# Scores of two heads as one product of 128 rows, with k turned into a block-diagonal tile

## The chip, the core and the metric

The kernel runs on one core of a Trainium2 chip. The core has five engines that work side by side and wait for one another through semaphores: TensorE (PE, matrix products; its weight loads are listed apart as PEld), VectorE (DVE), ScalarE (ACT), GpSimd (POOL) and SyncE (SP, which issues DMAs). The metric is the device time of one execution in microseconds (us).

## The reference

One sequence of 256 positions of width 1024 goes through two blocks, each of two layers, in float32.

- The first block's layer has two kinds of attention side by side, 8 heads each: **mla** (q and k of 96 values a head, made by low-rank products and a rotary part) and **moba** (q and k of 64 values a head, normed; with 256 positions it is causal attention with a bias per distance).
- The second block's layer is a gated feed-forward part, a mixer and a second feed-forward part. The mixer has three branches: **na** (8 heads of 64, a window on a grid with a bias table), **sw** (8 q heads on 2 k heads of 64, a sliding window with a sink) and **diff** (4 heads; each has two score maps of 64 values, whose softmaxes are subtracted).

```python
scores = einsum('bhrcd,bhrijd->bhrcij', qg, kg) * (d ** -0.5)        # na
scores = einsum('bkgnqd,bknjd->bkgnqj', qb, kb) * (d ** -0.5)        # sw
sc = einsum('bhtqd,bhtkd->bhtqk', qblk, k) * (d ** -0.5)             # diff
a = softmax(sc)[:, :, 0] - lam * softmax(sc)[:, :, 1]
s_own = einsum('bhqd,bhkd->bhqk', q_c, k_own) * scale + bias_own     # moba
```

Each map goes through a softmax and is multiplied by v.

## The kernel before

All weights come by DMA in pieces of 512 KB (SP, L2430), ScalarE copies each to `wh` in a shorter format and VectorE makes the rest `wl` (`raw - wh`), and TensorE runs three products for each piece of activations and weights (L498 to L502). These products fill most of the span.

Attention runs beside them. `pe`, `act` and `dve` are written as three programs that walk through the same stages; a stage's attention is a generator of `NU + 3 = 11` steps that is put into a queue `side` and moved on by `side.fill()` after each piece of weights of the products that follow (L543 and L544). So the order of each engine's work is written out, and the engines meet at semaphores only. In step `k` of `attention` (L556) TensorE transposes the probabilities of unit `k - 2`, makes the scores of unit `k` and multiplies unit `k - 3` by v. A unit is a pair of heads (or of maps) for one half of the queries, 8 units a stage. Between them VectorE masks the scores and takes the maximum, ScalarE takes the exponential and copies the transposed probabilities out of PSUM.

q and k are turned before that: `turn_heads` transposes blocks of 128 columns (two heads of 64) at TensorE, and ScalarE's `turn_heads` copies two blocks at a time from a PSUM bank to `qt`/`kt` (moba) or `qts`/`kts` (the profile's `mqt`, `mkt`). So of two heads one lies on partitions 0 to 63 and the other on 64 to 127. `half(hh)` picks the 64 partitions of a head, and a unit's scores are two products of 64 rows (L581 and L582), one for each head, into the two halves of a bank. For moba and na the pairs are `SAME_ROWS`, so both heads of a unit lie on the same 64 partitions; the units of sw and diff do too, for diff by a permuting copy of qc and kc (L1375 to L1379). mla's heads have 96 values and blocks of their own.

GpSimd makes the reciprocal roots of the norms (`rstd`, L2312), loads some vectors and the bias table of na (16 DMAs to `G`, L2390) and adds the branches. Its program is one list too. In the first layer of moba it issues the loads of `columns()`, makes the roots for q, issues the loads of `vectors()` and makes the roots for k.

Of the kernel before, what the change touches and what calls it, by code (L numbers as in the profile page):

```python
# [221 lines left out]
def half(hh):  # L222
    return slice(64 * (hh % 2), 64 * (hh % 2) + 64)
# [14 lines left out]
SAME_ROWS = ((0, 2), (1, 3), (4, 6), (5, 7))  # L238
# [8 lines left out]
def build(nc, d, out, ctx):  # L247
    def sb(name, shape, dt=F, where=ctx):
        return where.enter_context(nc.sbuf_tensor(name, shape, dt))
# [49 lines left out]
    gv = sg[:, :, :].rearrange("p t (h u) -> p (t h) u", u=256)  # L299
    b1.close()  # L300
# [19 lines left out]
    kts = [sb(f"mkt{i}", [128, 4, 256], F, mx) for i in range(2)]  # L320
# [69 lines left out]
    def moba_unit(l):  # L390
        def f(hh, t):
            nk = 128 * (t + 1)
            return {"q": qt[half(hh), hh // 2, t * 128:t * 128 + 128], "k": kt[half(hh), hh // 2, 0:nk], "nk": nk,
                    "bias": mbias[:, hh, 128 - 128 * t:256], "nscale": -0.125, "dv": 64, "o": hh, "si": hh,
                    "v": lambda k: qkv[:, k, 1024 + hh * 64:1024 + hh * 64 + 64]}
        return f
# [10 lines left out]
    def na_unit(l):  # L407
        def f(hh, t):
            return {"q": qts[0][half(hh), hh // 2, t * 128:t * 128 + 128], "k": kts[0][half(hh), hh // 2, :], "nk": 256,
                    "bias": nabh[:, hh, (2 - 2 * t) * 64:(2 - 2 * t) * 64 + 256], "nscale": -0.125,  # L410
                    "dv": 64, "o": hh, "si": hh, "v": lambda k: A[:, k, 1024 + hh * 64:1024 + hh * 64 + 64]}
        return f

    def sw_unit(l):
        def f(hh, t):
            g = hh // 4
            return {"q": qts[1][half(g), hh % 4, t * 128:t * 128 + 128], "k": kts[1][half(g), 0, :], "nk": 256,
                    "bias": cst[:, C_SW + 128 - 128 * t:C_SW + 384 - 128 * t], "nscale": -0.125, "dv": 64, "o": hh,
                    "si": hh, "sink": sk[:, l * 8 + hh:l * 8 + hh + 1],
                    "v": lambda k: B[:, k, 640 + g * 64:640 + g * 64 + 64]}  # L420
        return f

    def diff_unit(l):
        def f(hm, t):
            hh, m = hm // 2, hm % 2
            blk = 2 * (hh // 2) + m
            return {"q": qts[0][half(hh), blk, t * 128:t * 128 + 128], "k": kts[0][half(hh), blk, :], "nk": 256,
                    "bias": cst[:, C_ZERO:C_ZERO + 256], "nscale": -0.125, "dv": 128, "o": hh, "si": hm,
                    "v": lambda k: A[:, k, 1024 + hh * 128:1024 + hh * 128 + 128]}
        return f  # L430
# [6 lines left out]
    for l_ in range(NL):  # L437
        UNITS["moba", l_] = pairs(moba_unit(l_), SAME_ROWS)
        UNITS["mla", l_] = pairs(mla_unit(l_), IN_TURN)
        UNITS["na", l_] = pairs(na_unit(l_), SAME_ROWS)  # L440
        UNITS["sw", l_] = pairs(sw_unit(l_), IN_TURN)
        UNITS["diff", l_] = pairs(diff_unit(l_), IN_TURN)
# [3 lines left out]
    def pe(e):  # L446
# [396 lines left out]
    def act(e):  # L843
# [101 lines left out]
        def turn_heads(s, nblk, dst, width, old=None, scale=1.0):  # L945
            for j in range(0, nblk, 2):
                m = min(2, nblk - j)
                b = rot()
                w.wait_ge(*at("tr", s, j))
                if old:  # L950
                    w.wait_ge(*at(*old))
                ac_(dst[0:width, j:j + m, :], b[0:width, 0:m * 256].rearrange("p (c n) -> p c n", n=256),
                    scale=scale).then_inc(*up("qk", s, j))
# [98 lines left out]
        for l in range(NL):  # L1052
# [102 lines left out]
            turn_heads(("mobak", l), 4, kt, 128, scale=gp[:, 2 * l:2 * l + 1])  # L1155
# [137 lines left out]
        def mixer(s, l):  # L1293
# [27 lines left out]
            turn_heads((s, "nak"), 4, kts[0], 128, old=H[1][0])  # L1321
# [11 lines left out]
            def sw_steps():  # L1333
# [7 lines left out]
                turn_heads((s, "swk"), 1, kts[1], 128)  # L1341
# [32 lines left out]
            for i, nm in enumerate(("qc", "kc")):  # L1374
                gemm((s, nm), XT, 8, 512, scaled(*[  # L1375
                    (lambda t, i=i, z=z: A[:, t, i * 512 + z * 256:i * 512 + z * 256 + 256].rearrange(
                        "p (m b d) -> p b m d", m=2, b=2),
                     lambda ps, z=z: ps[:, z * 256:z * 256 + 256].rearrange("p (b m d) -> p b m d", b=2, m=2))
                    for z in range(2)], old=("od", "na", l, 1)))  # L1379
# [5 lines left out]
            turn_heads((s, "dfk"), 4, kts[0], 128)  # L1385
# [922 lines left out]
    def pool(e):  # L2308
# [26 lines left out]

        def columns():
# [16 lines left out]
        for l in range(NL):  # L2353
# [5 lines left out]
            if l == 0:  # L2359
# [5 lines left out]
                columns()  # L2365
            for nm in ("qb", "kb"):
# [12 lines left out]
        for l in range(NL):  # L2379
            for kind in ("f1", "mx", "f2"):  # L2380
# [4 lines left out]
                if kind == "mx":  # L2385
                    f_ = d["na_rpb_2"][l]
# [99 lines left out]
```

## Time and profile before

| | |
|---|---|
| time, median of 3 runs | 1642.59 us (1640.62 to 1644.59) |
| span of the profiled execution (first to last instruction; the page states no other time of it) | 1638.5 us |
| busy: PE, PEld | 97%, 80% |
| busy: DVE, ACT, POOL | 64%, 53%, 8% |
| mean granted TensorE clock | 0.997 |

The page gives, for one execution, the busy time of each engine, the chain of work that ended last and the costliest groups of instructions. A timeline row has the start, the duration, the engine, the line, the operation, the tile written and those read, and how many such instructions follow one another; a bracket at its end is the idle time of the engine before it, and who ended it. Products at TensorE overlap: their cost is read from one start to the next. One float32 product stands as two records with two weight loads; the products of the shorter format are one record.

### The profile page before, as it was taken

How to read it: one execution, taken by the hardware profiler on the slowest of the kernel's cores; microseconds unless marked ns; L12 is line 12 of the kernel's file. 1: busy time of each engine (PE TensorE's matmuls, PEld its weight loads, DVE VectorE, ACT ScalarE, POOL GpSimd, SP SyncE). 2: the span in 40 equal slices, each digit the busy share in tenths (PEclk: the TensorE clock that was granted, in tenths of full speed). 3: DMA queues.
4: the chain of work that ended last, by engine and by line, in shares of the span. 5: the costliest groups of instructions: out<-in, count | busy, mean ns of one | idle time of the engine just before them, and what ended most of it. 6: DMA issues, size and time to landing. Idle time of an engine off the chain costs nothing.

```text
span 1638.5 us, 21786 instructions
## 1 busy us (share of the span) xinstructions
PE 1589.8 (97%) x7796; PEld 1309.9 (80%) x7796; DVE 1049.9 (64%) x1742; ACT 863.9 (53%) x1520; POOL 128.6 (8%) x157
## 2 busy tenths in 40 slices
PE   4989999999999999999999999999999999999998
PEld 3877887788887788877788888888778887778886
DVE  6987876665656465676756556655646567675553
ACT  2676667454445555554644445444555555554442
POOL 0510021000001100021000000000200002100000
PEclk9999999999999999999999999999999999999999
DMA  9974673356555733546565556555573454665652
GB/s 341 303 240 155 194 238 117 116 185 201 177 176 166 214 122 109 162 126 204 193 202 177 185 178 205 171 190 189 159 205 111 127 155 123 216 196 179 196 180 75
DMA packets 149192, 293.27 MB, mean 179 GB/s; under 512 B 10214, under 2 KB 23316, under 8 KB 149084
## 3 DMA queue, kind: packets, MB, share of 16 engines
q1 hardware_dynamic: 143168, 276.60, 52.1%
q0 software_dynamic: 4800, 12.29, 3.2%
q10 hardware_dynamic: 1116, 2.99, 0.5%
q8 instruction: 62, 1.02, 0.2%
q14 instruction: 46, 0.38, 0.1%
HBM read 290.77 MB, written 1.06 MB: 178 GB/s over the span
## 4 chain that ended last, share of the span: by engine, by line
PE 84%; DVE 5%; DMA 5%; ACT 3%; issue 2%; POOL 1%; SPq 0%; DVEq 0%; POOLq 0%; ACTq 0%
PE pb L454 79%; PE pb L458 4%; DMA raw<-in_w_in 3%; DVE wl L1440 1%; DMA raw<-in_w_ada 1%; ACT wh L856 1%; DVE xt_l L1437 1%; POOL st L2317 0%; DVE h L1437 0%; ACT pb L856 0%; ACT xt_h L856 0%; ACT ti L856 0%; DVE mk L1440 0%; DVE st L1922 0%; ACT th L856 0%
## 5 line engine op out<-in xcount | busy, mean ns | idle before, releaser
L856 ACT ACTIVATE wh<-raw 128x1024 fp32r<-128x1024 f32 (+1 forms) x484 | 506.2, 1052 | 430.1 <-PE pb L454 398.3
L1440 DVE TENSOR_TENSOR wl<-raw,wh 128x1024 fp32r<-128x1024 f32 (+1 forms) x484 | 582.1, 1219 | 209.1 <-ACT wh L856 205.2
L454 PE MATMUL pb<-wh,xt_h 128*128 128x512 f32 (+2 forms) x1536 | 590.7, 385 | 4.9 <-issue 2.8
L454 PE MATMUL pb<-wh,xt_l 128*128 128x512 f32 (+2 forms) x1536 | 584.3, 380 | 2.0 <-DVE xt_l L1437 1.7
L454 PE MATMUL pb<-wl,xt_h 128*128 128x512 f32 (+2 forms) x1536 | 581.4, 379 | 0.0
L454 PEld LDWEIGHTS pb<-wh,xt_l 128*128 128x128 f32 x1536 | 289.7, 189 | 64.1 <-DVE xt_l L1437 10.2
L454 PEld LDWEIGHTS pb<-wh,xt_h 128*128 128x128 f32 x1536 | 290.1, 189 | 61.3 <-issue 10.6
L454 PEld LDWEIGHTS pb<-wl,xt_h 128*128 128x128 f32 x1536 | 290.3, 189 | 49.8
L2317 POOL TENSOR_TENSOR st<-st,cols 128x1 f32<-128x1 f32 (+2 forms) x56 | 57.7, 1038 | 1088.5 <-DVE st L1437 836.6
L454 PE MATMUL pb<-wh,big_h 128*128 128x512 f32 x352 | 138.7, 394 | 0.0
L454 PE MATMUL pb<-wl,big_h 128*128 128x512 f32 x352 | 138.6, 394 | 0.0
L454 PE MATMUL pb<-wh,big_l 128*128 128x512 f32 x352 | 136.7, 388 | 0.0
L454 PEld LDWEIGHTS pb<-wh,big_h 128*128 128x128 f32 x352 | 66.1, 188 | 15.1
L454 PEld LDWEIGHTS pb<-wh,big_l 128*128 128x128 f32 x352 | 66.1, 188 | 14.8
L454 PEld LDWEIGHTS pb<-wl,big_h 128*128 128x128 f32 x352 | 66.2, 188 | 13.0
L856 ACT ACTIVATE p<-p,st 128x256 f32<-128x256 f32 x96 | 48.1, 502 | 50.6 <-DVE st L1443 50.5
L1437 DVE SCALAR_TENSOR_TENSOR sgt<-ti,pb 128x512 f32<-128x512 f32 (+1 forms) x48 | 30.8, 643 | 59.5 <-ACT ti L856 59.4
L1437 DVE SCALAR_TENSOR_TENSOR hid<-pb,few,sgt 128x512 f32<-128x512 f32 (+1 forms) x48 | 33.9, 706 | 54.4 <-PE pb L454 54.4
L856 ACT ACTIVATE pt<-pb 128x512 f32<-128x512 f32 (+1 forms) x80 | 40.3, 503 | 34.7 <-PE pb L458 34.7
L454 PE MATMUL pb<-mkt,mqt 64*128 64x256 f32 x192 | 53.0, 402 | 0.0
L856 ACT ACTIVATE big_h<-pb 128x512 fp32r<-128x512 f32 x44 | 24.1, 596 | 47.9 <-PE pb L458 47.9
L2405 POOL TENSOR_TENSOR G<-G,mg 128x512 f32<-128x512 f32 x16 | 24.2, 1519 | 263.5 <-DVE mg L1437 262.9
(225 smaller groups left out, 1501.3 us busy)
## 6 DMA issues: line engine op xcount, KB each, us to landing
raw<-in_ffn_w_gu SPq DMA_DIRECT2D x176, 512.0 KB, 4.5
raw<-in_w_in SPq DMA_DIRECT2D x148, 512.0 KB, 4.3
raw<-in_ffn_w_down SPq DMA_DIRECT2D x88, 512.0 KB, 3.9
raw<-in_w_ada SPq DMA_DIRECT2D x48, 512.0 KB, 5.4
raw<-in_w_out SPq DMA_DIRECT2D x32, 512.0 KB, 4.3
raw<-in_w_branch SPq DMA_DIRECT2D x24, 512.0 KB, 3.6
raw<-in_w_in SPq DMA_DIRECT2D x8, 416.0 KB, 4.9
G<-in_na_rpb POOLq DMA_DIRECT2D x32, 96.0 KB, 8.5
```

What stands on the lines that cost most here:

```text
L454: return e.matmul(o, a, b, start=start, stop=stop)
L458: return e.transpose(o, a, ident[0:n, 0:n])
L856: return e.activation(o, a, func, **kw)
L1437: return e.scalar_tensor_tensor(out=o, in0=a, scalar=s, in1=b, op0=op0, op1=op1)
L1440: return e.tensor_tensor(o, a, b, op)
L2317: e.tensor_tensor(stat(n, "rs", *name), v, halves.to_broadcast([128, n]) if n > 1 else halves, ALU.pow).then_inc(*up("rs", *name))
L2405: e.tensor_tensor(m, m, mg[mg_at(n, n0, t)][:, :], ALU.add).then_inc(*up("mrg", g, t))
```

## The change

A stage's turned k is written into a tile that is twice as wide and filled with zeros first: of each block, the head on partitions 0 to 63 goes to columns 0 to 255, the head on partitions 64 to 127 to columns 256 to 511. One product of all 128 rows, q of both heads against that block, then gives the scores of both heads. To that end a unit's two heads are now those of one block (`IN_TURN`; for sw, whose q lies otherwise, `FOUR_APART`), qc and kc are no longer permuted, ScalarE's `turn_heads` copies each bank of k in two parts, and GpSimd fills the tiles with zeros. mla stays as it is; the tile of moba is the memory of `kt`, which mla uses too, so it is filled again in the second layer.

```diff
+def both(q, k, nk):
+    return {"q": q, "k": k.rearrange("p (j n) -> p j n", n=256)[:, :, 0:nk]}
+def upper_half(v):
+    return v[0:64, :, 0:256]
+def lower_half(v):
+    return v[64:128, :, 256:512]
-SAME_ROWS = ((0, 2), (1, 3), (4, 6), (5, 7))
+FOUR_APART = ((0, 4), (1, 5), (2, 6), (3, 7))
...
+    ktz = kt[:, :, :].rearrange("p (b z) n -> p b (z n)", z=2)
-    kts = [sb(f"mkt{i}", [128, 4, 256], F, mx) for i in range(2)]
+    kz = [sb("mkz0", [128, 4, 512], F, mx), sb("mkz1", [128, 1, 512], F, mx)]
...
-            return {"q": qts[0][half(hh), hh // 2, t * 128:t * 128 + 128], "k": kts[0][half(hh), hh // 2, :], "nk": 256,
+            return {"both": both(qts[0][:, hh // 2, t * 128:t * 128 + 128], kz[0][:, hh // 2, :], 256), "nk": 256,
...
-                    for j, u in enumerate(line[k][1]):
-                        last = mm(b[:, j * 256:j * 256 + u["nk"]], u["q"], u["k"], True, True)
+                    first = line[k][1][0]
+                    if "both" in first:
+                        last = mm(b.rearrange("p (j n) -> p j n", n=256)[:, :, 0:first["nk"]], first["both"]["q"],
+                                  first["both"]["k"], True, True)
...
+                if zeros:
+                    w.wait_ge(*at("zeros", *zeros))
+                    ac_(upper_half(dst[:, j:j + m, :]), from_[0:64], scale=scale if scale == 1.0 else scale[0:64])
+                    ac_(lower_half(dst[:, j:j + m, :]), from_[64:128],
+                        scale=scale if scale == 1.0 else scale[64:128]).then_inc(*up("qk", s, j))
+                    continue
...
-                gemm((s, nm), XT, 8, 512, scaled(*[
-                    (lambda t, i=i, z=z: A[:, t, i * 512 + z * 256:i * 512 + z * 256 + 256].rearrange(
-                        "p (m b d) -> p b m d", m=2, b=2),
...
+                gemm((s, nm), XT, 8, 512, scaled((lambda t, i=i: A[:, t, i * 512:i * 512 + 512], as_is),
+                                                 old=("od", "na", l, 1)))
...
+        def zeros(v, *key):
+            e.memset(v[:, :, :], 0.0).then_inc(*up("zeros", *key))
...
                 columns()
+            if l:
+                w.wait_ge(*at("sc", "mla", 0, NU - 1))
+            zeros(ktz, "moba", l)
             for nm in ("qb", "kb"):
...
                 if kind == "mx":
+                    zeros(kz[0], "na", l)
+                    zeros(kz[1], "sw", l)
                     f_ = d["na_rpb_2"][l]
```

How the instructions stand on TensorE in the first na stage, steps 2 and 3 of the attention, before (a row is one product, not a record; `p` are the probabilities, `A` holds v, `wh` is a weight piece of the products beside):

```order
L454 MATMUL pb<-wh,xt_l 128x512
L458 MATMUL pb<-cst,p_0 128x128 x4
L454 MATMUL pb<-mkt,mqt 128x256 x2
L458 MATMUL pb<-cst,p_1 128x128 x4
L454 MATMUL pb<-mkt,mqt 128x256 x2
L454 MATMUL pb<-A,pt_0 128x64 x4
```

and of the changed kernel (its lines have other numbers):

```order
L463 MATMUL pb<-wh,xt_l 128x512
L467 MATMUL pb<-cst,p_0 128x128 x4
L463 MATMUL pb<-mkz,mqt 128x512
L467 MATMUL pb<-cst,p_1 128x128 x4
L463 MATMUL pb<-mkz,mqt 128x512
L463 MATMUL pb<-A,pt_0 128x64 x4
```

The places stay; two products of 256 columns became one of 512.

GpSimd in the first layer of moba, from the last loads of `columns()` (`cg`) over the roots for q (two `TENSOR_TENSOR`) to those for k, in the changed kernel:

```order
L2365 DMA cg<-in_mla_q_g 64x1
L2365 DMA cg<-in_mla_k_g 64x1
L2355 MEMSET kt 128x2048
L2334 TENSOR_TENSOR st<-st,cols 128x8 x2
L2350 DMA bc<-in_mla_q_g 128x192
```

The fill of `kt` is new; it stands ahead of the roots for q, and ten loads of `vectors()` and the roots for k follow. In each mixer two fills (`mkz`, 2048 and 512 columns) stand in the same way ahead of the 16 loads to `G`.

## Rows read from the trace of the kernel before

**Rows 1.** The chain that ended last, share of the span by engine (page, part 4).
```profile
PE 84%; DVE 5%; DMA 5%; ACT 3%; issue 2%; POOL 1%; SPq 0%; DVEq 0%; POOLq 0%; ACTq 0%
```

**Rows 2.** Groups by form, TensorE: busy us, mean ns, idle before.
```profile
L454 PE MATMUL pb<-mkt,mqt 64*128 64x256 f32 x192 | 53.0, 402 | 0.0
...
L454 PE MATMUL pb<-kt,qt 64*128 64x256 f32 x32 | 9.0, 402 | 0.4 <-ACT pt L856 0.4
...
L454 PE MATMUL pb<-kt,qt 64*128 64x128 f32 x32 | 5.7, 299 | 0.0
```

**Rows 3.** Timeline of TensorE in the first na stage: start, duration, instruction.
```profile
561.79 0.60 PE L458 MATMUL pb<-cst,p 128*128 128x128 f32 x4
562.32 1.13 PE L454 MATMUL pb<-mkt,mqt 64*128 64x256 f32 x4
563.38 0.66 PE L458 MATMUL pb<-cst,p 128*128 128x128 f32 x4
563.96 1.13 PE L454 MATMUL pb<-mkt,mqt 64*128 64x256 f32 x4
565.02 1.10 PE L454 MATMUL pb<-A,pt 128*128 128x64 f32 x8
565.93 0.48 PE L454 MATMUL pb<-wh,xt_h 128*128 128x512 f32 x1
```

**Rows 4.** Timeline of TensorE in the second mla stage.
```profile
289.06 0.38 PE L458 MATMUL pb<-cst,pb 128*128 128x128 f32 x2
289.27 1.03 PE L454 MATMUL pb<-kt,qt 96*128 96x256 f32 x4
290.14 0.56 PE L454 MATMUL pb<-mkv,pt 128*128 128x64 f32 x4
290.53 0.61 PE L458 MATMUL pb<-cst,pb 128*128 128x128 f32 x4
```

**Rows 5.** Timeline of TensorE, first scores of the first na stage.
```profile
557.86 1.14 PE L454 MATMUL pb<-mkt,mqt 64*128 64x256 f32 x8
558.93 0.50 PE L454 MATMUL pb<-wh,xt_h 128*128 128x512 f32 x1
```

**Rows 6.** Timeline of TensorE, the products that spread the gate's row.
```profile
157.46 1.94 PE L454 MATMUL pb<-acc,cst 128*128 128x512 f32 x4
159.23 0.27 PE L458 MATMUL pb<-cst,ob 128*128 128x128 f32 x1
```

**Rows 7.** Timeline of TensorE in both moba stages, where it stands idle.
```profile
84.74 0.55 PE L458 MATMUL pb<-cst,qkv 128*128 128x128 f32 x3 [0.62 <-DVE qkv L1440]
86.64 0.66 PE L458 MATMUL pb<-cst,qkv 128*128 128x128 f32 x4 [1.36 <-ACT qt L856]
...
249.69 1.13 PE L454 MATMUL pb<-kt,qt 64*128 64x256 f32 x4 [0.41 <-ACT pt L856]
...
266.92 1.10 PE L454 MATMUL pb<-qkv,pt 128*128 128x64 f32 x8 [0.76 <-ACT pt L856]
```

**Rows 8.** Timeline of POOL in moba's stages and ahead of na.
```profile
78.31 5.65 POOL L2317 TENSOR_TENSOR st<-st,cols 128x8 f32<-128x8 f32 x2
...
261.25 1.74 POOL L2317 TENSOR_TENSOR st<-st,cols 128x8 f32<-128x8 f32 x1 [4.41 <-DVE st L1434]
...
538.72 1.18 POOL L2327 DMA_DIRECT2D ring<-in_b_gate  x2
```

**Rows 9.** Timeline of ScalarE in the second moba stage: an exponential.
```profile
263.62 0.51 ACT L856 ACTIVATE pb<-pb,st 128x256 f32<-128x256 f32 x1 [2.80 <-DVE st L1443]
```

**Rows 10.** Timeline of ScalarE at the entry of the first na stage.
```profile
554.81 1.10 ACT L856 ACTIVATE mkt<-pb 128x512 f32<-128x512 f32 x2
```

**Rows 11.** Waits of the whole span: us in total, times, longest.
```profile
ACT wh L856 <- PE pb L454: 398.3, 266, 4.5
```

**Rows 12.** Groups by form, POOL: busy us, mean ns, idle before.
```profile
L2405 POOL TENSOR_TENSOR G<-G,mg 128x512 f32<-128x512 f32 x16 | 24.2, 1519 | 263.5 <-DVE mg L1437 262.9
...
L2338 POOL MEMSET cg<- 128x8 f32 x1 | 0.1, 123 | 0.0
```

**Rows 13.** Timeline of VectorE: the mask work that reads `G`.
```profile
552.65 3.35 DVE L1437 SCALAR_TENSOR_TENSOR nab<-G,cst 128x3072 f32<-128x3072 f32 x1
```

More of the change, by code:

```diff
@@ L219, in groups @@
     return [chunks[:head]] + [[c] for c in chunks[head:len(chunks) - tail]] + [chunks[len(chunks) - tail:]]
-def half(hh):
-    return slice(64 * (hh % 2), 64 * (hh % 2) + 64)
+def both(q, k, nk):
[4 more added lines that the diff above has]
+    return v[64:128, :, 256:512]
 def heads(v, d):
@@ L392, in f @@
             nk = 128 * (t + 1)
-            return {"q": qt[half(hh), hh // 2, t * 128:t * 128 + 128], "k": kt[half(hh), hh // 2, 0:nk], "nk": nk,
+            return {"both": both(qt[:, hh // 2, t * 128:t * 128 + 128], ktz[:, hh // 2, :], nk), "nk": nk,
                     "bias": mbias[:, hh, 128 - 128 * t:256], "nscale": -0.125, "dv": 64, "o": hh, "si": hh,
@@ L416, in f @@
             g = hh // 4
-            return {"q": qts[1][half(g), hh % 4, t * 128:t * 128 + 128], "k": kts[1][half(g), 0, :], "nk": 256,
+            return {"both": both(qts[1][:, hh % 4, t * 128:t * 128 + 128], kz[1][:, 0, :], 256), "nk": 256,
                     "bias": cst[:, C_SW + 128 - 128 * t:C_SW + 384 - 128 * t], "nscale": -0.125, "dv": 64, "o": hh,
@@ L424, in f @@
         def f(hm, t):
-            hh, m = hm // 2, hm % 2
-            blk = 2 * (hh // 2) + m
-            return {"q": qts[0][half(hh), blk, t * 128:t * 128 + 128], "k": kts[0][half(hh), blk, :], "nk": 256,
+            hh = hm // 2
+            return {"both": both(qts[0][:, hh, t * 128:t * 128 + 128], kz[0][:, hh, :], 256), "nk": 256,
                     "bias": cst[:, C_ZERO:C_ZERO + 256], "nscale": -0.125, "dv": 128, "o": hh, "si": hm,
@@ L437, in build @@
     for l_ in range(NL):
-        UNITS["moba", l_] = pairs(moba_unit(l_), SAME_ROWS)
+        UNITS["moba", l_] = pairs(moba_unit(l_), IN_TURN)
         UNITS["mla", l_] = pairs(mla_unit(l_), IN_TURN)
-        UNITS["na", l_] = pairs(na_unit(l_), SAME_ROWS)
-        UNITS["sw", l_] = pairs(sw_unit(l_), IN_TURN)
+        UNITS["na", l_] = pairs(na_unit(l_), IN_TURN)
+        UNITS["sw", l_] = pairs(sw_unit(l_), FOUR_APART)
         UNITS["diff", l_] = pairs(diff_unit(l_), IN_TURN)
@@ L580, in attention @@
                         w.wait_ge(*at(*r))
-                    for j, u in enumerate(line[k][1]):
-                        last = mm(b[:, j * 256:j * 256 + u["nk"]], u["q"], u["k"], True, True)
+                    first = line[k][1][0]
+                    if "both" in first:
+                        last = mm(b.rearrange("p (j n) -> p j n", n=256)[:, :, 0:first["nk"]], first["both"]["q"],
+                                  first["both"]["k"], True, True)
+                    else:
+                        for j, u in enumerate(line[k][1]):
+                            last = mm(b[:, j * 256:j * 256 + u["nk"]], u["q"], u["k"], True, True)
                     last.then_inc(*up("sc", *a, k))
@@ L943, in to_xt_rows, with turn_heads @@
                             scale=cscale(c + j)).then_inc(*up("xh", s, t, c + j))
-        def turn_heads(s, nblk, dst, width, old=None, scale=1.0):
+        def turn_heads(s, nblk, dst, width, old=None, scale=1.0, zeros=None):
             for j in range(0, nblk, 2):
@@ L1154, in act @@
             w.wait_ge(*at("gp"))
-            turn_heads(("mobak", l), 4, kt, 128, scale=gp[:, 2 * l:2 * l + 1])
+            turn_heads(("mobak", l), 4, ktz, 128, scale=gp[:, 2 * l:2 * l + 1], zeros=("moba", l))
             side.add(attention("moba", l), NU + 3)
@@ L1320, in mixer @@
             turn_heads((s, "naq"), 4, qts[0], 128, old=H[1][0])
-            turn_heads((s, "nak"), 4, kts[0], 128, old=H[1][0])
+            turn_heads((s, "nak"), 4, kz[0], 128, old=H[1][0], zeros=("na", l))
             side.add(attention("na", l), NU + 3)
@@ L1340, in sw_steps @@
                 turn_heads((s, "swq"), 4, qts[1], 128)
-                turn_heads((s, "swk"), 1, kts[1], 128)
+                turn_heads((s, "swk"), 1, kz[1], 128, zeros=("sw", l))
                 yield
@@ L1384, in mixer @@
             turn_heads((s, "dfq"), 4, qts[0], 128)
-            turn_heads((s, "dfk"), 4, kts[0], 128)
+            turn_heads((s, "dfk"), 4, kz[0], 128, zeros=("na", l))
             side.add(attention("diff", l), NU + 3)
```

6 lines of the change are left out of this document (2 added, 4 removed).

## The prediction, made before the changed kernel ran

> **What bounds the kernel now.** I read the page's chain of waits first, then the list of groups, then the timeline of the stretches in which scores are made. The chain [rows 1] is TensorE for 84% of the span: nothing else is late for long, so a microsecond that TensorE spends less is a microsecond of the kernel, except where it arrives early at something that is itself late. Where that is, the "idle before" brackets of its timeline tell [rows 7].
>
> The score products on half of the array are 64 steps (4 kinds of attention, 2 layers, 8 steps), and each float32 product stands as two records: 192 + 32 + 32 = 256 records, four a step [rows 2]. The reader should look at the starts, not at the durations, which overlap. From 561.79 to 565.93 [rows 3] TensorE does four transposes, a score step, four transposes, a score step and eight products with v: 4.14 us. The same kinds of work around the scores of mla, which use 96 rows, take [rows 4]: two transposes 0.21, a score step of four records of 256 columns 0.87, four products with v 0.39. By these the stretch should take 0.42 + 0.87 + 0.42 + 0.87 + 0.78 = 3.36 us. It takes 0.78 more, 0.39 for each score step of 64 rows; the step itself is 1.06 (562.32 to 563.38) instead of 0.87, and the rest lies at both seams. So going from full-array work to 64 rows and back costs nearly 0.4 us, which the 96-row products don't pay.
>
> One place is different: at 557.86 eight records, two steps of which the first uses rows 0 to 63 and the second rows 64 to 127, pass in 1.07 us [rows 5]: the halves ran side by side.
>
> **The change part by part.**
>
> *Scores.* Each step becomes one product of 128 rows and 512 columns, two records. The streamed columns stay the same (2 x 512 for 4 x 256). The trace has float32 products of just this size: four records of 128 rows and 512 columns from 157.46 to 159.23 [rows 6], 0.44 each with the first one's load, so 0.88 a step, as the 0.87 of the four short ones. What goes is the crossing into 64 rows and out: I take 0.38 us a step. Its bounds are 0 (if the crossing belongs to the wait ahead of a score and not to the rows) and 0.39.
>
> In the six stages of na, sw and diff no bracket stands at TensorE between the steps, and VectorE and ScalarE wait for it there, so I count all of it: 48 steps less the two side by side, 46 x 0.38 = 17.5 us. The pair at 557.86 loses its overlap: 2 x 0.88 = 1.76 in place of 1.07 + 0.2 (its seams: half of the 0.39 each), so 0.5 is lost. Together 17.0.
>
> The Trainium skill speaks against the change here: "TensorE: Matmul & The Clock Gate", Part 3, says that a product of few rows takes as long as one of 128, and that the gain lies in setting two of them on different row groups, where they run at once. The trace agrees at that one place. By that rule full rows give the overlap away; but the other steps pair two heads on the same rows, so the sum loses it once.
>
> *moba.* Here TensorE waits. In layer 1 it stands 0.41 at 249.69 and 0.76 at 266.92, both for ScalarE's copies [rows 7]. Behind them is a chain that doesn't pass TensorE: ScalarE stands 2.80 until 263.62 for VectorE [rows 9], which keeps its order and stands in it for the reciprocal roots that POOL makes from 261.25 in 1.74 [rows 8]. What TensorE gains after about 242 ends in longer waits. Before, two steps (0.76), and about 0.3 at the step of 249.69: I take 1.0 of 8 x 0.38 = 3.0. In layer 0 the same chain stands and ScalarE is held up by late weights besides: I take 0.2. Bounds for both layers: 0 and 6.1.
>
> *The zeros.* POOL gets six fills, four of 2048 columns and two of 512. The page has no such fill: a memset of 8 columns is 0.12 us, a two-input add of 512 columns 1.52 [rows 12]. A fill of 2048 lies between 0.12 and four such adds, 6.1. An add moves three operands, a fill one: I take a third, 2.0. In layer 1 of moba POOL is idle before it. In the mixers the two fills (2.5) stand ahead of the 16 loads of the bias table; POOL issues the last of them before 538.7 [rows 8], and VectorE reads the table at 552.65 [rows 13], 14 us later; hidden. In layer 0 of moba the fill is not hidden: POOL works without a break to the roots of k, from 78.31 for 5.65 [rows 8]; VectorE scales k by them, and TensorE turns the result at 84.74, with three transposes to about 85.1; then it stands anyway until 86.64 for ScalarE [rows 7]. So 1.5 of the fill is covered, 0.5 is paid; between 0 and 6.1 - 1.5 = 4.6.
>
> The Trainium skill's "GPSIMD Engine Reference", section 3.1, gives 2.6 cycles per element for elementwise work at POOL. As an estimate with the 1.2 GHz of the "Trainium Kernel Development and Optimization" page (NeuronCore Architecture) that is 4.4 us for a fill, and moba's layer 0 would lose 2.9 instead of 0.5; no row of a long fill shows it.
>
> *The copies of k.* ScalarE copies each bank twice, on 64 partitions each; a row stays as long, so I price each as a present copy. Two take 1.10 in the first na stage, from 554.81 [rows 10], so the 14 more cost 7.7 us at ScalarE, 1.1 at the entry of a stage. There the two more end about 557.0, ahead of the scores at 557.86 [rows 5]. Without that cover the scores of a stage would start up to 1.1 later, in each of ten stages. The weights' copies behind them come out later too, but ScalarE makes most of those with room: it stands 398.3 us for TensorE to free the buffers [rows 11]. The permuting copies of qc and kc, two halves each, become one: a little less, also hidden. I count 0 for all of this; bounds -1 (a gain) and 4 (a third of the entries lose all).
>
> *Sum.* 17.0 + 1.0 + 0.2 - 0.5 = 17.7 us less. On the profiled span of 1638.5 that is 1620.8. The runs shown have a median of 1642.59, 4.1 above that span, for what lies around it; I carry these over: 1642.6 - 17.7 = **1624.9**.
>
> **Rivals.**
>
> A. *Everything arrives.* If moba's chain moves with TensorE, all 62 single steps pay: 62 x 0.38 = 23.6, less 0.5 and 0.5: 22.6, so 1620. For it: parts of that chain begin at scores. Against: the brackets of 0.41 and 0.76 would already have to be TensorE's own doing.
>
> B. *The fill is slow and the entries lose.* A fill of 4.4 to 6 us costs 2.9 to 4.6 in moba's layer 0, POOL's neighbours run slower beside it, and copies delay half of the entries by 1: 17.7 - 4 - 5 gives some 9 less: 1634. For it: POOL's small work is slow. Against: the room of 1 to 4 us at each entry that I looked at.
>
> C. *The crossing isn't one of rows (slower).* If the 0.39 belongs to any product that waits for another engine, because its operand can't be loaded ahead, nothing is saved; the lost overlap (0.5), the fill (0.5 to 4.6) and some entries (1) remain: 1642.6 + 2 to 6, about 1645. It decides if the new score steps still begin 0.2 us after the last transpose. Against it: mla's scores wait in the same way and show 0.21 for two transposes and then go on [rows 4].
>
> D. *Nothing moves*: the saving is taken back by weights that arrive too late in a faster TensorE. Against: ScalarE waits for TensorE to free the buffers, not the other way [rows 11]. 1642.
>
> **How the numbers follow.** My forecast (mixers pay, moba doesn't) 0.70, A 0.13, B 0.11, C 0.04, D 0.02. About 0.2% (3 us) is what a measurement of this kernel can tell from no change. Forecast, A and B are all faster: 0.94; D the same: 0.02; C slower: 0.04. The forecast's own range is 1622 to 1629: half of moba's room one way, the fill's bound of 4.6 the other. A takes the low end to 1618; with the runs' spread of 2 us on either side, 1617. The upper end takes in most of B: 1632.
>
> **What would show it.** Right: a score step of two records that starts 0.11 after the last transpose ahead of it (0.42 for four) and lasts 0.86 to 0.88; 128 fewer records of products at TensorE; na, sw and diff of both layers shorter by 2 to 3 us each; TensorE's bracket near 266.9 longer than 0.76. Wrong: score steps of over 1 us; brackets behind ScalarE's copies of k at the start of the na, sw and diff scores; a fill over 3 us with TensorE's bracket at 86.6 longer by as much.

## The result and the profile after

The changed kernel takes 1633.52 us (median of 4 runs, 1631.56 to 1634.19) against 1643.32 of the kernel before on the same chip: ratio 0.9941, 95% interval 0.9929 to 0.9954. That is 9.8 us less. The forecast was 17.7 less, 1624.9, with a range from 1617 to 1632: the direction was right, about half of the gain came, and the time lies above the range. Timed again later (run 12) it took 1632.28, ratio 0.9931 (0.9919 to 0.9944).

In the views that follow, the product's line is L463 (before: L454), the transposes' L467, ScalarE's L870. The chain of waits, which answers to [rows 1]:

```profile
PE 83%; DVE 6%; DMA 4%; ACT 3%; POOL 2%; issue 2%; SPq 0%; DVEq 0%; POOLq 0%; ACTq 0%
```

The score groups of TensorE, which answer to [rows 2]: 256 records became 128, with 128 rows each.

```profile
L463 PE MATMUL pb<-mkz,mqt 128*128 128x512 f32 x96 | 48.9, 593 | 0.0
L463 PE MATMUL pb<-kt,qt 128*128 128x512 f32 x16 | 8.5, 613 | 2.2 <-ACT pt L870 2.2
...
L463 PE MATMUL pb<-kt,qt 128*128 128x256 f32 x16 | 4.8, 385 | 0.0
```

The stretch of the first na stage that [rows 3] show, now:

```profile
569.46 0.60 PE L467 MATMUL pb<-cst,p 128*128 128x128 f32 x4
569.89 1.02 PE L463 MATMUL pb<-mkz,mqt 128*128 128x512 f32 x2
570.75 0.60 PE L467 MATMUL pb<-cst,p 128*128 128x128 f32 x4
571.19 1.02 PE L463 MATMUL pb<-mkz,mqt 128*128 128x512 f32 x2
572.05 1.00 PE L463 MATMUL pb<-A,pt 128*128 128x64 f32 x8
572.86 0.47 PE L463 MATMUL pb<-wh,xt_h 128*128 128x512 f32 x1
```

From the first start to the last it is 3.40 us, where before it was 4.14 and the prediction's sum 3.36. A step is 0.86, four transposes 0.43. So the steps themselves became as short as predicted. The prediction also named a sign by stage, 2 to 3 us less each, and for sw and diff it came: from the first turn of `B` in layer 1, where sw begins, to the entry of na in layer 2 TensorE takes 601.34 us before (602.84 to 1204.18) and 595.28 after (608.22 to 1203.50), at a granted clock of 1.00 in both. That is 6.1 less for sw and diff, 3.0 a stage.

The time is lost elsewhere. At the entry of the first na stage TensorE now stands 3.63 us, where it stood 0.50, and then runs slower:

```profile
555.05 1.47 PE L467 MATMUL pb<-cst,A 128*128 128x128 f32 x12
560.16 0.66 PE L467 MATMUL pb<-cst,A 128*128 128x128 f32 x4 [3.63 <-ACT mqt L870]
...
562.02 0.63 PE L463 MATMUL pb<-wh,xt_l 128*128 128x512 f32 x1
562.45 0.63 PE L463 MATMUL pb<-wh,xt_h 128*128 128x512 f32 x1
```

The starts are 0.43 apart, and 0.23 elsewhere. A window of that stretch (us, then busy time of PE, PEld, DVE, ACT and POOL, then PEclk, the granted clock, the DMA engines' busy share and GB/s) says why: 0.50 is the lower of TensorE's two levels, 1.2 GHz, and here it follows the idle time.

```profile
562.00:564.00 2.00, 2.00 (x6) 1.58 (x5) 0.00 (x0) 1.92 (x3) 0.00 (x0) 0.50 0.89 333
```

The bracket names ScalarE's copies of q, but ScalarE's own timeline shows what they stood behind: a piece of weights that had not landed.

```profile
553.19 1.06 ACT L870 ACTIVATE wh<-raw 128x1024 fp32r<-128x1024 f32 x1 [3.75 <-DMA raw<-in_w_in]
557.41 1.06 ACT L870 ACTIVATE wh<-raw 128x1024 fp32r<-128x1024 f32 x1 [3.15 <-DMA raw<-in_w_in]
558.37 1.25 ACT L870 ACTIVATE A<-pb,few 128x512 f32<-128x512 f32 x2
559.51 1.08 ACT L870 ACTIVATE mqt<-pb 128x512 f32<-128x512 f32 x2
```

In the kernel before, the piece was there at 551.75, just in time; the same two places, ScalarE and TensorE:

```profile
551.75 1.06 ACT L856 ACTIVATE wh<-raw 128x1024 fp32r<-128x1024 f32 x1 [0.28 <-DMA raw<-in_w_in]
...
554.50 0.66 PE L458 MATMUL pb<-cst,A 128*128 128x128 f32 x4 [0.50 <-ACT mqt L856]
```

And the chain of waits, cut to this stretch, has the same DMA in both kernels, first before, then after (start, us, what):

```profile
536.14 15.59 DMA raw<-in_w_in
```

```profile
538.65 18.73 DMA raw<-in_w_in
```

It takes 3.1 us longer. It is also issued 2.5 us later, but so late is everything by then: the stages ahead of it ended later. GpSimd shows what is new there: two fills, and the 16 loads of the bias table behind them (before, the loads began at 528.39).

```profile
530.91 2.28 POOL L2355 MEMSET mkz<- 128x2048 f32 x2
533.13 10.34 POOL L2416 DMA_DIRECT2D G<-in_na_rpb  x16
```

While those loads and the two to `ring` behind them are under way the DMA engines are busy all the time, and move less than when the weights have them alone (the last two numbers, busy share and GB/s):

```profile
548.00:552.00 4.00, 4.00 (x19) 3.32 (x18) 1.22 (x1) 1.06 (x1) 0.00 (x0) 1.00 1.06 225
...
558.00:560.00 2.00, 0.00 (x0) 0.00 (x0) 2.00 (x2) 2.00 (x5) 0.00 (x0) 1.00 1.08 374
```

In moba, which answers to [rows 7], TensorE's waits in the second stage grew from 0.41 and 0.76 to these:

```profile
249.22 1.13 PE L463 MATMUL pb<-kt,qt 128*128 128x512 f32 x2 [0.18 <-ACT pt L870]
...
252.18 1.12 PE L463 MATMUL pb<-kt,qt 128*128 128x512 f32 x2 [1.21 <-ACT pt L870]
...
269.41 1.10 PE L463 MATMUL pb<-qkv,pt 128*128 128x64 f32 x8 [1.50 <-ACT pt L870]
```

### The profile page after: what moved, and what is told of

Its sections match the earlier page's. It is cut to its first block, busy times and chain, and to the rows that moved or that the text cites. A ratio compares the mean times of both kernels' runs of the same rounds, so it can differ in the third digit from the quotient of the medians.

```text
span 1629.8 us, 21547 instructions
## 1 busy us (share of the span) xinstructions
PE 1569.5 (96%) x7668; PEld 1292.3 (79%) x7668; DVE 1050.8 (64%) x1742; ACT 870.7 (53%) x1526; POOL 137.7 (8%) x163
## 3 DMA queue, kind: packets, MB, share of 16 engines
HBM read 290.77 MB, written 1.06 MB: 179 GB/s over the span
## 4 chain that ended last, share of the span: by engine, by line
PE 83%; DVE 6%; DMA 4%; ACT 3%; POOL 2%; issue 2%; SPq 0%; DVEq 0%; POOLq 0%; ACTq 0%
PE pb L463 78%; PE pb L467 4%; DMA raw<-in_w_in 3%; DVE wl L1457 1%; POOL st L2334 1%; DMA raw<-in_w_ada 1%; ACT wh L870 1%; DVE xt_l L1454 1%; ACT pb L870 1%; DVE mkv L1454 1%; DVE h L1454 0%; POOL cg L2365 0%; POOL bc L2350 0%; DMA bias_scratch<-mk 0%; ACT xt_h L870 0%
## 5 line engine op out<-in xcount | busy, mean ns | idle before, releaser
L870 ACT ACTIVATE wh<-raw 128x1024 fp32r<-128x1024 f32 (+1 forms) x484 | 505.9, 1051 | 435.5 <-PE pb L463 398.1
L463 PE MATMUL pb<-wh,xt_h 128*128 128x512 f32 (+2 forms) x1536 | 593.7, 387 | 6.1 <-ACT xt_h L870 3.3
L463 PE MATMUL pb<-wh,xt_l 128*128 128x512 f32 (+2 forms) x1536 | 585.3, 381 | 2.6 <-DVE xt_l L1454 1.7
L463 PE MATMUL pb<-wl,xt_h 128*128 128x512 f32 (+2 forms) x1536 | 581.8, 379 | 0.0
L463 PEld LDWEIGHTS pb<-wh,xt_l 128*128 128x128 f32 x1536 | 290.2, 189 | 65.1 <-DVE xt_l L1454 10.2
L463 PEld LDWEIGHTS pb<-wh,xt_h 128*128 128x128 f32 x1536 | 290.3, 189 | 61.8 <-issue 10.1
L463 PEld LDWEIGHTS pb<-wl,xt_h 128*128 128x128 f32 x1536 | 290.3, 189 | 52.4 <-issue 2.2
L463 PE MATMUL pb<-wh,big_h 128*128 128x512 f32 x352 | 138.7, 394 | 0.0
L463 PE MATMUL pb<-wl,big_h 128*128 128x512 f32 x352 | 138.6, 394 | 0.0
L463 PE MATMUL pb<-wh,big_l 128*128 128x512 f32 x352 | 136.8, 389 | 0.0
L463 PEld LDWEIGHTS pb<-wh,big_h 128*128 128x128 f32 x352 | 66.1, 188 | 15.1
L463 PEld LDWEIGHTS pb<-wh,big_l 128*128 128x128 f32 x352 | 66.1, 188 | 14.8
L463 PEld LDWEIGHTS pb<-wl,big_h 128*128 128x128 f32 x352 | 66.2, 188 | 13.0
L870 ACT ACTIVATE p<-p,st 128x256 f32<-128x256 f32 x96 | 48.1, 502 | 38.9 <-DVE st L1460 38.9
L870 ACT ACTIVATE pt<-pb 128x512 f32<-128x512 f32 (+1 forms) x80 | 40.3, 503 | 28.2 <-PE pb L467 28.2
L870 ACT ACTIVATE big_h<-pb 128x512 fp32r<-128x512 f32 x44 | 24.2, 596 | 47.9 <-PE pb L467 47.9
L463 PE MATMUL pb<-mkz,mqt 128*128 128x512 f32 x96 | 48.9, 593 | 0.0
L2431 POOL TENSOR_TENSOR G<-G,mg 128x512 f32<-128x512 f32 x16 | 24.2, 1519 | 253.3 <-DVE mg L1454 252.8
```

The source lines that it names most:

```text
L463: return e.matmul(o, a, b, start=start, stop=stop)
L870: return e.activation(o, a, func, **kw)
L2431: e.tensor_tensor(m, m, mg[mg_at(n, n0, t)][:, :], ALU.add).then_inc(*up("mrg", g, t))
```

## The experiments

Times are medians; ratios, with their 95% intervals, are against the kernel before on the same chip, and a gain or loss given beside a ratio is worked out from it. In the edits `...` stands for code that is not shown, and the comments are mine. My theory after the two traces: the steps pay as predicted; the fills ahead of the bias table delay weights at the na entries; moba is not paced by TensorE.

**1. Fills behind the loads.**

```diff
-                    zeros(kz[0], "na", l)
-                    zeros(kz[1], "sw", l)
...                  # the 16 loads to G
+                    zeros(kz[0], "na", l)
+                    zeros(kz[1], "sw", l)
```

> The changed kernel, but in each mixer the two fills stand behind the 16 loads of the bias table at GpSimd instead of ahead of them. Theory (the loads, issued 2.3 us later, take the DMA engines while the weights of the na entry are on their way; ScalarE waits for such a weight piece and has the copies of q and k queued behind it): TensorE's idle time at the entry of the first na stage goes from 3.63 back to about 0.5, that of the second from 1.87 to about 0.6, and the half-clock stretch behind the first (about 1.4 us) is gone. Together 3.1 + 1.4 + 1.3 = 5.8 us less than the changed kernel's 1633.5: about 1628. Rival (ScalarE's doubled copies of k make the entries late): the idle times stay and the time stays at 1633 to 1634.

1627.26 us, ratio 0.9903 (0.9888 to 0.9919): 6.3 less than the changed kernel, as the theory has it, and 5.0 less than that kernel's second time (run 12). But the entries' waits were 2.11 and 2.00, not 0.5: the first became shorter and lost its slow stretch, the second stayed.

```profile
556.87 0.66 PE L467 MATMUL pb<-cst,A 128*128 128x128 f32 x4 [2.11 <-ACT mqt L870]
```

So by the times the position of the fills costs 5 to 6 us; that they are all of the entry's wait is not so.

**2. The first moba fill moved as well.**

```diff
+        zeros(ktz, "moba", 0)          # behind the loads of the positions
...
             if l:
                 w.wait_ge(*at("sc", "mla", 0, NU - 1))
-            zeros(ktz, "moba", l)
+                zeros(ktz, "moba", l)
```

> As the run before, and the fill for the first layer of moba stands at the start of GpSimd's program, behind the loads of the positions, where GpSimd stands idle for over 20 us. Theory (in the first moba stage the fill of 1.83 us lies on the chain roots of q, loads of the vectors, roots of k, VectorE's scaling, TensorE's turns): the stage gets 1.8 us back, and part of the half-clock stretch behind it, so 2 to 3 us less than the run before: about 1625.5. Rival (the fill was covered, ScalarE's doubled copies made the stage late): nothing, 1628.

1629.04, ratio 0.9913 (0.9900 to 0.9927): nothing gained, the rival's number. GpSimd's roots began earlier, but took longer, so that those of k ended 0.6 earlier only (85.04 against 85.62).

**3. The fills alone**, in the kernel before:

```diff
+            e.memset(kt[:, :, :], 0.0)                      # moba
...
+                    e.memset(kts[0][:, :, :], 0.0)          # ahead of the loads to G
+                    e.memset(kts[1][:, :, :], 0.0).then_inc(*up("filled", l))
+                    e.memset(kz[:, :, :], 0.0)
```

> The kernel before, with GpSimd's fills added and nothing else: 2048 columns of the turned-k tile in each moba stage, and 1024 + 1024 + 512 columns ahead of the loads of the bias table in each mixer; scores, pairs and copies are those of before. Theory (the fills cost by what they delay): moba of the first layer loses 1.8 us and some more at half clock, the first na entry 3 to 5, the second 1.3: 6 to 9 us in all, 1649 to 1652. Rival (as I predicted, the fills are hidden but for 0.5 us): 1643.5 to 1644.

1648.81, ratio 1.0035 (1.0023 to 1.0048): 6 us slower. The fills do this without any other part of the change; that they are hidden is wrong. TensorE waits 3.50 and 2.39 at the two entries. The second is near the 2.05 and 1.93 of runs 11 and 13, which have no fills there, so it is not shown to be the fills' doing; and the 6 us count moba's two fills as well.

**4. Two products a step**, of 128 rows and 256 columns:

```diff
-                        last = mm(b.rearrange(...)[:, :, 0:first["nk"]], first["both"]["q"], first["both"]["k"], True, True)
+                        for j in range(2):
+                            last = mm(b[:, j * 256:j * 256 + first["nk"]], first["both"]["q"],
+                                      first["both"]["k"][:, j, :], True, True)
```

> The changed kernel, but each score step is two products of 128 rows and 256 columns instead of one of 512; zeros, copies and pairs stay. Theory (the 0.39 us a step belong to the crossing between 64 and 128 rows): the same as the changed kernel, 1633.5, a step of four records in 0.87. Rival (they belong to the number of products, or to what can be loaded ahead): 46 steps lose half or all of it, 1642 to 1652.

1629.98, ratio 0.9921 (0.9908 to 0.9933). TensorE's timeline in na:

```profile
564.41 0.60 PE L467 MATMUL pb<-cst,p 128*128 128x128 f32 x4
564.85 1.03 PE L463 MATMUL pb<-mkz,mqt 128*128 128x256 f32 x4
565.72 0.60 PE L467 MATMUL pb<-cst,p 128*128 128x128 f32 x4
```

Four records in 0.87, transposes in 0.44: the number of products costs nothing, the 64 rows did. Its interval overlaps those of the changed kernel (here and in run 12), so the 2 to 3 us between them are not told apart.

**5. The copies of k alone**, in the kernel before:

```diff
-                ac_(dst[0:width, j:j + m, :], ...)
+                    ac_(dst[0:64, j:j + m, :], from_[0:64], ...)
+                    ac_(dst[64:128, j:j + m, :], from_[64:128], ...).then_inc(*up("qk", s, j))
```

> The kernel before, but ScalarE copies each bank of turned k in two parts of 64 partitions instead of one of 128; tiles, pairs and scores are those of before. Theory (in moba ScalarE is the engine that is late, so its four copies of 0.69 in place of two of 0.64 come out at TensorE; in na, sw and diff they lie beside weights): the second moba stage loses 1.5 us, the first 0 to 1.5, the other stages together under 1: 1644.5 to 1646. Rival (as I predicted, all hidden): 1643.

1642.80, ratio 1.0004 (0.9995 to 1.0013): no cost of the copies is seen there, and by the interval it is 2 us at most. My theory of this run did not come true, though the interval still reaches its low end; the prediction's 0 fits.

**6. Moba undone**, with the fills behind the loads: moba's units, pairs, copies and fill are those of before, the rest is run 1.

> The changed kernel with the mixers' fills behind the loads (as in the first run of the study), and moba as in the kernel before: 64-row products, pairs on the same rows, one copy a bank, no fill. Theory (moba's 16 steps gave nothing, since its ScalarE pays for the doubled copies and its GpSimd for the fill what TensorE gains): the same as that run, 1626 to 1628. Rival (moba pays as the other stages do, 0.38 us a step): 6 us slower than that run, 1633.

1624.93, ratio 0.9895 (0.9878 to 0.9911), a little below the theory and far from the rival: full rows in moba gain nothing. The mixers alone give 17.3 us (1643 times 0.0105), where the prediction had 17.0. With run 9 this is the fastest kernel of the study.

**7. Long rows in the loads of the bias table.**

```diff
-                                tensor=f_.tensor, offset=f_.offset + (5 - r) * 31 - 48 + 465 * hh,
-                                ap=[[1, 64], [31, 6], [1, 64]])).then_inc(*landed("G", l))
+                                tensor=f_.tensor, offset=f_.offset + 420 * hh + 64 * r,
+                                ap=[[1, 64], [64, 6], [1, 64]])).then_inc(*landed("G", l))
```

> The changed kernel, but the 16 loads of the bias table take rows of 384 neighbouring values in place of six rows of 64, the same bytes in longer pieces; the values are not those of the table, so na's output is not the reference's. The fills stay ahead of the loads. Theory (the entry of na waits for a weight piece that shares the DMA engines with these loads, which are slow by their short rows): TensorE's idle time at the two entries goes from 3.63 and 1.87 to under 0.5, the weight pieces land within 5 us there, and with the half-clock stretch 5 to 6 us go: 1627 to 1628.5. Rival (the entry is late by the copies at ScalarE or by the fills themselves): both stay, 1633.

1626.14, ratio 0.9900 (0.9887 to 0.9914), below the theory's 1627 to 1628.5. With the fills still ahead, TensorE no longer waits at either entry, and the weight piece ahead of the copies of `A`, `mqt` and `mkz` is there when ScalarE comes to it:

```profile
552.39 1.06 ACT L870 ACTIVATE wh<-raw 128x1024 fp32r<-128x1024 f32 x1 [1.66 <-PE pb L463]
```

```profile
555.74 1.22 PE L467 MATMUL pb<-cst,A 128*128 128x128 f32 x8
556.71 0.48 PE L463 MATMUL pb<-wh,xt_h 128*128 128x512 f32 x1
```

The share of GpSimd's DMA queue shows what became less: it moves the same packets and bytes in less of the engines' time (525 to 562 us, the changed kernel, then this run; packets, MB, share of the 16 engines' time).

```profile
q0 software_dynamic: 928, 2.10, 29.2%
```

```profile
q0 software_dynamic: 928, 2.10, 21.8%
```

So the entry is late by what the loads do to the weights, not by the fills' own time or the copies.

**8. Half of the loads later**, for heads 4 to 7, in run 1:

```diff
+                        if part:
+                            w.wait_ge(*at("qk", (s, "nak"), 2))
```

> The first run of the study (fills behind the loads), and the loads for heads 4 to 7 are issued only when ScalarE has copied k of na; VectorE makes the masked table in two halves, the second ahead of its third step. Theory (the loads hold up the weights of the entry even with the fills out of the way; half of them takes 10 us less of the DMA engines): the idle times of 2.11 and 2.00 there go to under 0.5, 3 to 4 us less than that run: 1623.5 to 1624.5. Rival (the loads then hold up the weights behind the entry, or the third step waits for the second half of the table): 1627 or more.

1638.39, ratio 0.9974 (0.9965 to 0.9983). Both sides came: the waits at the entries are gone, and the third step waits for the late half, first at VectorE, then at TensorE (4.74 here, 4.98 in the second layer):

```profile
572.60 1.76 DVE L1454 SCALAR_TENSOR_TENSOR nab<-G,cst 128x1536 f32<-128x1536 f32 x1 [8.29 <-DMA G<-in_na_rpb]
```

```profile
576.09 0.64 PE L467 MATMUL pb<-cst,p 128*128 128x128 f32 x4 [4.74 <-ACT p L870]
```

**9. The mixers alone, with a quarter of the loads later** (heads 6 and 7, ahead of the fourth step); the edit is shown against run 8, and moba is that of run 6:

```diff
-                            for hh in range(4 * part, 4 * part + 4):
+                            for hh in (range(6), range(6, 8))[part]:
```

> The kernel with moba undone (mixers alone, fills behind the loads), and of the bias table only the loads of heads 0 to 5 stand ahead of the entry of na; the four for heads 6 and 7 are issued when ScalarE has copied k, and VectorE makes that quarter of the masked table ahead of its fourth step. Theory (the loads hold up the weights of the entry by the time that they take the DMA engines, about 1.3 us a load): four loads less end the idle times of 0.45 and 1.71 at the entries, and four loads land within 10 us, ahead of the fourth step some 18 us later: 1624.9 - 2 = 1623 with no new wait. Rival (the late quarter is late again, as the late half was by 5 us): 1626 to 1630.

1625.31, ratio 0.9887 (0.9872 to 0.9903). No wait at the entries and none at the fourth step, but the time is that of run 6 within the spread (1622.13 to 1627.20). The time alone decides nothing; the profiles, split below, show the 2 us. The 1.3 us a load that I expected (10 for run 8's half) is not shown: 29.2% of 37 us (run 7) is 10.8 us for the 16 loads and two others, under 0.7 a load.

**10. One copy in moba**, in run 1:

```diff
+                    if s[0] == "mobak":
+                        ac_(upper_half(dst[:, j:j + m, :]), from_[0:64], scale=scale[0:64]).then_inc(*up("qk", s, j))
+                        continue
```

> The first run of the study (fills behind the loads) with moba's copies of k for the heads on partitions 64 to 127 left out, so that the odd heads of moba have scores of zero and its output is not the reference's; ScalarE has two copies there as the kernel before. Theory (in moba the doubled copies, at the engine that is late, take back what TensorE gains): TensorE's waits for ScalarE of 1.21 and 0.20 in the second moba stage go, 1.4 us, and up to 1.4 in the first: 1624.5 to 1626, about the time with moba undone. Rival (the copies are hidden, and moba ends late by GpSimd's and VectorE's chain alone): 1627, with the waits only moved to 266.

1626.84, ratio 0.9900 (0.9885 to 0.9914). The time does not part theory and rival; the waits do, and they speak for the rival: 0.20, 1.21 and 1.50 stay to the hundredth. The timelines show what comes next in line: VectorE has two pieces of weight work ahead of the second step's masks, ScalarE stands for it, and from there on ScalarE has no gap until 252.8.

```profile
241.89 1.22 DVE L1460 TENSOR_TENSOR wl<-raw,wh 128x1024 fp32r<-128x1024 f32 x1
243.03 1.28 DVE L1457 SCALAR_TENSOR_TENSOR acc<-raw,st,acc 128x1024 f32<-128x1024 f32 x1
244.22 0.28 DVE L1463 CUSTOM_DVE_ANT_0 pb<-pb,mbias 128x128 f32<-128x128 f32 x1
```

```profile
244.55 0.40 ACT L870 ACTIVATE pb<-pb,st 128x128 f32<-128x128 f32 x1 [0.38 <-DVE st L1463]
```

```profile
251.66 1.12 PE L463 MATMUL pb<-kt,qt 128*128 128x512 f32 x2 [1.21 <-ACT pt L870]
```

**11. The change in moba alone**, na, sw and diff as before.

> The change in moba alone: full-row scores, pairs, doubled copies of k and the fill there; na, sw and diff as in the kernel before. Theory (moba is paced by ScalarE, VectorE and GpSimd; what TensorE saves in its 16 steps turns into waits, and the fill makes the first stage later): not faster than before, 1643 to 1646. Rival (its steps pay as the others do, 0.38 us each): 1637 to 1639.

1646.22, ratio 1.0017 (1.0008 to 1.0026): 2.8 us slower (1.3 to 4.3). The theory's number.

**12. The changed kernel again.**

> The changed kernel as it is, timed in five rounds beside the kernel with the change in moba alone, since the kernel with two products a step came out at 1630, 3.5 us below it. If the two products are faster by themselves: 1632 to 1635 again. If it is the chip or the few executions: 1629 to 1631.

1632.28 (1627.94 to 1633.65), ratio 0.9931 (0.9919 to 0.9944): inside the first expectation, with single executions in the second. It leaves open whether two products are faster than one. Its profile, of the shortest of six executions, has shorter waits at the entries, 1.99 and 1.66, and again a stretch at half clock behind the first:

```profile
556.81 0.66 PE L467 MATMUL pb<-cst,A 128*128 128x128 f32 x4 [1.99 <-ACT mqt L870]
```

```profile
558.00:560.00 2.00, 2.00 (x6) 1.62 (x5) 0.00 (x0) 1.94 (x4) 0.00 (x0) 0.50 1.06 389
```

So the 3.63 belongs to one execution, and a single wait is weak evidence in this kernel.

**13. Moba alone without its costs**: run 11 with the fill at the start (as in 2) and one copy (as in 10).

> The change in moba alone, with the fill of the first layer at the start of GpSimd's program and with one copy a bank (the odd heads of moba have scores of zero, so its output is not the reference's). Theory (moba is paced by the lists of ScalarE and VectorE, whatever the fill and the copies cost): still no gain, 1642.5 to 1646. Rival (fill and copies hide behind one another, so that taking one away alone showed nothing): with both gone TensorE's 6 us come out, 1637 to 1640.

1643.51, ratio 1.0006 (0.9997 to 1.0016). No gain with both costs gone.

**14. Half of moba's scores**, in the kernel before:

```diff
+                        if name == "moba" and j:
+                            continue
                         last = mm(b[:, j * 256:j * 256 + u["nk"]], u["q"], u["k"], True, True)
```

> The kernel before, with the second of the two 64-row products of each moba step left out (the odd heads' scores are what lay in that half of the bank, so its output is not the reference's); all else stays. TensorE has 8 x 0.22 + 8 x 0.43 = 5.2 us less to do there. Theory (TensorE doesn't pace moba): 1641.5 to 1644. Rival (it does, and the changed kernel loses its gain there by the fill and the copies): 1637 to 1638.

1643.64, ratio 1.0006 (0.9997 to 1.0015). By the estimate above TensorE has 5.2 us less to do, and nothing is gained: it does not pace moba. The saving turns into a wait, here 1.44 at the step that waited 0.41 before:

```profile
249.97 0.70 PE L454 MATMUL pb<-kt,qt 64*128 64x256 f32 x2 [1.44 <-ACT pt L858]
```

The windows of the second moba stage (columns as above; PEclk is the third number from the end) of the kernel before, of run 11 and of run 14:

```profile
236.00:282.00 46.00, 44.20 (x252) 35.74 (x251) 31.87 (x94) 34.68 (x88) 7.34 (x5) 1.00 0.37 122
```

```profile
236.00:282.00 46.00, 42.58 (x236) 34.23 (x233) 29.85 (x86) 34.97 (x83) 7.35 (x5) 0.96 0.37 120
```

```profile
236.00:282.00 46.00, 43.88 (x240) 35.31 (x240) 31.88 (x94) 35.46 (x89) 7.35 (x5) 0.96 0.38 127
```

Here the longer waits go with a lower clock: 1.00 before, 0.96 in both. It is common, but no rule: of the eleven profiles with longer waits in moba (runs 1, 2, 4, 7, 8 and 10 to 14 and the changed kernel) two have 1.00 in this window, the changed kernel's first among them; of the five others four have it.

**The profiles, split at one product.** All sixteen have this product behind the last moba stage, ahead of the mixers; before, then after:

```profile
330.02 0.50 PE L454 MATMUL pb<-wh,xt_l 128*128 128x512 f32 x1 [0.42 <-DVE xt_l L1437]
```

```profile
332.59 0.50 PE L463 MATMUL pb<-wh,xt_l 128*128 128x512 f32 x1 [0.42 <-DVE xt_l L1454]
```

From there to the end of the span, where the mixers are:

| | us |
|---|---|
| before; mixers as before (runs 5, 11, 13, 14) | 1308.5; 1309.1 to 1310.6 |
| fills alone (run 3) | 1315.1 |
| fills ahead of the loads (changed kernel twice, run 4) | 1295.3 to 1297.2 |
| fills behind the loads (runs 1, 2, 10) | 1293.3 to 1294.2 |
| the same with moba as before (run 6); long rows (run 7) | 1292.2; 1292.2 |
| run 9, no wait at the entries | 1290.0 |
| run 8, with its two new waits | 1306.5 |

Of the 5 to 6 us that the position of the fills costs by the times, these show 1 to 4. The product itself starts anywhere from 329.6 (run 6) to 335.4 (run 9), and those two have the same moba: up to there executions differ by more than the change in moba is worth, which can hide run 9's 2 us in its time.

Not tried: leaving the zeros out and letting the two 64-row products of a step run side by side on the two halves of the rows, as [rows 5] show it once. No run shows what that would give.

## Why the prediction was wrong, step by step

- *Scores, 0.38 a step, 17.0 in the mixers: right.* The step is 0.86 and the seams are gone; run 6 measures 17.3. Run 4 shows that the rows are the cause, not the number of products (rival C is out).
- *"In the mixers the two fills ... VectorE reads the table at 552.65, 14 us later; hidden": this step failed.* I followed the delayed loads to the engine that reads them, and there it held nearly: VectorE waited 0.33 and 1.46 for the table in the two layers. But the loads share the DMA engines with the weights (busy share 1.06, and 225 GB/s in place of 374). Begun 2.3 us later beside the rest, they were still on their way when the last piece ahead of the entry was; it took 18.73 us from its issue instead of 15.59. ScalarE keeps its order, the copies of q and k stand behind that piece, and TensorE stood 3.63 and then ran a stretch at half clock. Runs 1, 3 and 7 show it from three sides: 5 to 7 us by the times and 1 to 7 by the split profiles, where I had 0. Why the waits of 2.11 and 2.00 stay with the fills behind the loads is open. The row that should have warned me is the 0.50 at 554.50: the entry had no room at all, and I had put no group on it.
- *Moba, +1.2 less 0.5 for the fill: the sign failed.* It loses 2.8 (run 11); beside the other parts it loses 1.3, with overlapping intervals (run 1 against run 6). That TensorE waits there was seen, but I still counted a third of the saving. Run 14 shows that nothing of it arrives. Where the 2.8 go is not shown: the clock may take some, what the fill and the copies add together may be 2 us (run 11 against 13, whose intervals overlap), neither alone was to be seen, and some 2 us more than before stand behind the split in run 11's profile, in stages that it does not change.
- *The fill's size: right.* 1.83 us for 2048 columns, estimated 2.0. The estimate of 4.4 from the Trainium skill's "GPSIMD Engine Reference" (section 3.1, 2.6 cycles per element) did not come true; the section explains that rate by the two inputs of an add, and a fill has none, so it was the wrong rate to take.
- *Copies of k at 0: right in the kernel before* (run 5). Four copies took 2.41 in na (two: 1.10, [rows 10]).
- *The pair at 557.86 loses its overlap, 0.5: right.* From its start to that of the second product behind it, it now takes 1.94 us, where it took 1.40 (557.86 to 559.26). TensorE's timeline after, and the one row of before that [rows 5] lack:

```profile
564.99 1.88 PE L463 MATMUL pb<-mkz,mqt 128*128 128x512 f32 x4
566.30 0.79 PE L463 MATMUL pb<-wh,xt_h 128*128 128x512 f32 x1
566.93 0.40 PE L463 MATMUL pb<-wl,xt_h 128*128 128x512 f32 x1
```

```profile
559.26 0.40 PE L454 MATMUL pb<-wl,xt_h 128*128 128x512 f32 x1
```

- *Slips that decided nothing.* The copies of k stand in eight stages, not ten. The bracket at 86.64 covers 1.36 of the fill, not 1.5. The low end of the range does not follow from its terms: A is 1620, and 2 less is 1618, not 1617.

The sum with the measured sizes: 17.3 - 6.2 (run 1 against the changed kernel, 0.0038 of 1643; 4.6 against run 12) - 2.8 = 8.3 to 9.9, against 9.8 and 11 measured. The rest is within what these intervals leave.

Rival B had the right mechanism in part (a fill that costs at the entries) and a near time, 1634, but it took the fill to be slow and the copies to be late; neither was so.

## What to carry to other kernels

When an instruction moves past DMA issues, ask not only who reads what these bring, but which other transfers they will now overlap, and whether an engine that keeps its order has urgent work behind one of those. A saving on the engine that bounds the kernel is worth its full size only in stages which that engine paces; one run that takes work away there, whatever it computes, tells it beforehand. Where a transfer or a wait ends as close to its need as the 0.28 and 0.50 here, there is no room, and the cost of missing it can be more than the wait, since the clock may follow. And where executions of one kernel differ by as much as the effect, split the profiles at an instruction ahead of it before reading whole times.

## What the runs showed of the hardware

- Loads of 96 KB in rows of 256 bytes and the same bytes in rows of 1536 bytes have a median time to landing of 9.4 and 8.2 us, little apart; yet with the long rows they took 21.8% of the engines' time in place of 29.2% (both with two other loads), and the weights beside them came in time.
- A small VectorE operation (`ang`, 128x32) took 0.22 us before, 1.43 when GpSimd's fill ran beside it (it ended at 71.06, the fill at 71.02), and 0.18 in run 2, where the fill stood elsewhere. In GpSimd, two roots of 8 columns took from 3.37 to 5.70 us in different stages and runs; those of q took 4.34 in run 1 and 5.27 in run 2, which so gained 0.6 only of the fill's 1.87. What stretches them was not tested.
- Every profile has stretches at half clock in the first moba stage (mean clock 0.88 to 0.97 from 79 to 137 us), behind waits of TensorE, but not behind every wait (in the changed kernel's profile the wait of 1.50 at 269.41 had none). Where the mean clock is higher, the execution is shorter: run 9's four took 1627.2, 1622.1, 1626.6 and 1624.0 us at 0.994, 0.998, 0.994 and 0.995. The profiled execution of the kernel before, at 0.997, was a short one too, so that the 4.1 us that I carried over from its span to the median held some of this: the changed kernel's profiled execution has 1.8 around its span (1631.56 and 1629.8), and so has every later one, to 0.1.
- The entries' waits differed between profiles with the loads in the same place: 0.50 and 0.56 in the kernel before, 0.98 and 2.05 in run 11, 0.66 and 1.93 in run 13; 2.11 and 2.00 in run 1, 0.45 and 1.71 in run 6; 3.63 and 1.87 in the changed kernel, 1.99 and 1.66 in run 12. What orders the loads and the weights at the DMA engines stays open.
